# Dilated keys and values as one N=512 product with turned keys, and 11 rows for gate bias and final gain

## What was changed

One product makes dilated keys and values of the first two groups together, by token: x is stationary, 256 key and 256 value columns are moving (tiles `kv` for dilation 1, `kv4` for dilation 4). The keys are then turned by ten transposes and copied by ScalarE. Stages are placed behind other tiles. Gate biases and final gains come as one block of 11 rows, which ScalarE and VectorE split into high and low parts; a matmul with K=11 adds bias over root to each gate chunk, ScalarE reads the chunk from PSUM for the tanh, and two matmuls spread the final gains into two PSUM banks.

```diff
-for _kind, _own in (("sv", [("dq", 0, COLS, k) for k in range(0, KC, 2)]),
-                    ("dk", [("dq", 1, REST, 0), ("dq", 1, REST, 4), ("dk", 1, REST, 0), ("dk", 1, REST, 4)]),
-                    ("dv", [("dv", 1, REST, 0), ("dv", 1, REST, 4)])):
-    for _i, _k in enumerate(range(0, KC, 2)):
-        cut(_kind, 0, KC, row_blocks=(_k,))
-        if _i < len(_own):
-            _own_kind, _chunk, _width, _own_k = _own[_i]
-            cut(_own_kind, _chunk, KC, _width, (_own_k,))
+for _kind, _n, _width, _k in (
+        [tile for k in range(0, KC, 2) for tile in (("sv", 0, COLS, k), ("dq", 0, COLS, k))]
+        + [("kv", 0, COLS, 0), ("kv4", 0, COLS, 0), ("kv4", 0, COLS, 2), ("kv", 0, COLS, 2), ("kv4", 0, COLS, 4), ("kv4", 0, COLS, 6),
+           ("kv", 0, COLS, 4), ("dq", 1, REST, 0), ("dq", 1, REST, 4), ("kv", 0, COLS, 6)]
+        + [(kind, 1, REST, k) for kind in ("dk", "dv") for k in (0, 4)]):
+    cut(_kind, _n, KC, _width, (_k,))
...
-           ("dk", 0): ["dk1_0", "dk1_1", "dk4"], ("dv", 0): ["dv1_0", "dv1_1", "dv4"]}
-KV_END = LAST["dv", 0] + 1
+           ("kv", 0): [f"d{b}" for b in range(4)]}
+KV_END = LAST["dv", 1] + 1
+BANKS_FREE = LAST["kv", 0] + 1
...
+STAGES += [(27, "tk", 4), (27, "tk_", 4), (28, "tk", 0), (28, "tk_", 0), (29, "tk", 1), (29, "tk_", 1)]
...
+STAGES += [(LAST["cb", 1] + 3, "split_conv", 0), (35, "rows", 0), (37, "rows_", 0), (FIRST["c", 0] - 4, "gf", 0),
+           (FIRST["c", 0] - 3, "gf", 1)]
...
-                    sp.wait_ge(tile_done, KV_END)
-                    for b in range(2):
-                        sp.dma_start(brow[b][:], x["bgate"][b]).then_inc(brow_in[b], 16)
                     sp.wait_ge(kv_used, 8)
                     sp.dma_start(xtok[:], x["xtok"]).then_inc(xtok_in, 16)
                     sp.dma_start(bias[:].rearrange("p a b -> p (a b)"), x["bias"]).then_inc(bias_in, 16)
                     sp.dma_start(vwin[:], x["vwin"]).then_inc(vwin_in, 16)
-                if n == FIRST["out", 0] // 2 + RING:
-                    await_taken(sp, "slo")
-                    await_taken(sp, "lo")
-                    sp.wait_ge(gate_made, 6)
-                    sp.dma_start(gfin[:], x["gfin"]).then_inc(gfin_in, 16)
+                if n == KV_END // 2 + RING - 1:
+                    sp.wait_ge(tile_done, KV_END)
+                    sp.dma_start(rows[:], x["rows"]).then_inc(rows_in, 16)
...
+            def keys_turned(t):
+                key = f"tk{t}"
+                if t == 4:
+                    copy(k4T[:], wide(await_bank(act, key), 2, QUARTER)).then_inc(taken(key), 1)
+                else:
+                    copy(k1T[:, t, :], await_bank(act, key)[:, :]).then_inc(taken(key), 1)
...
+            def split_rows(_):
+
+                act.wait_ge(rows_in, 16)
+                copy(rows_split[:], rows[:]).then_inc(rows_high, 1)
+                act.wait_ge(rows_high, 1)
+                copy(rows[:], rows[:], scale=row_whole).then_inc(rows_high, 1)
+                act.wait_ge(root_made, 1)
+                copy(root_split[:, 3, :], root[:]).then_inc(root_made, 1)
...
             def gate(b, n):
 
-                await_taken(act, (f"g{b}", n))
+                src = await_chunk(act, (f"g{b}", n))[0:W, :]
                 if (b, n) == (0, 0):
                     act.wait_ge(v_out, 16)
-                nc.scalar.activation(tg[:, b, COLS * n:COLS * n + COLS], gate_in[:, n, :], ACT.Tanh, scale=0.5).then_inc(gate_made, 1)
+                    act.wait_ge(rows_made, 3)
+                nc.scalar.activation(tg[:, b, COLS * n:COLS * n + COLS], src, ACT.Tanh, scale=rs_half[:]).then_inc(
+                    taken((f"g{b}", n)), 1)
                 if (b, n) == (2, 1):
...
-                    elif key == "dk4":
-                        ins = tt(k4T[:], wide(src, 2, QUARTER), over(quarter(rs_slots), 2), ALU.mult)
-                    elif key == "dv4":
-                        ins = nc.vector.tensor_scalar(v4[:], src[:, 0:2 * P], rs[:, RC + 4:RC + 5], None, ALU.mult)
-                    elif chunk[0] == "dk":
-                        ins = tt(k1T[:, t, :], src[:, :], rs_slots, ALU.mult)
                     else:
-                        ins = tt(v1[:, 2 * t:2 * t + 2, :], wide(src, 2, 2 * P), along(rs[:, RC + 2 * t:RC + 2 * t + 2], 2 * P),
-                                 ALU.mult)
+                        await_bank(dve, "sz3")
+                        dve.wait_ge(own_k_made, 1)
+                        ins = nc.vector.tensor_scalar(kv1[:, t, :], src[:, :], rs[:, RC + t:RC + t + 1], None, ALU.mult)
                     ins.then_inc(taken(key), 1)
...
+                elif kind == "kv4":
+                    nc.vector.tensor_scalar(kv4[:], await_chunk(dve, chunk)[:, :], rs[:, RC + 4:RC + 5], None,
+                                            ALU.mult).then_inc(taken(chunk), 1)
...
-                    stt(gate_in[:, n, :], await_chunk(dve, chunk)[0:W, :], rs[0:W, RC + 5:RC + 6], brow[b][:, COLS * n:COLS * n + COLS],
-                        ALU.mult, ALU.add).then_inc(taken(chunk), 1)
...
-                    dve.wait_ge(gfin_in, 16)
-                    tt(y[:, cols], h[:, cols], gfin[:, cols], ALU.mult).then_inc(y_gain, 1)
+                    half = c0 // COLS
+                    dve.wait_ge(gains_made, half + 1)
+                    gains = bank["ZR"[half] + "0"][0:W, c0 - COLS * half:c0 - COLS * half + width]
+                    tt(y[:, cols], h[:, cols], gains, ALU.mult).then_inc(y_gain, 1)
...
+            def own_roots(_):
+
+                nc.vector.reciprocal(root[:], rs[0:ROWS, 0:W]).then_inc(root_made, 1)
+                nc.vector.tensor_scalar(rs_half[:], rs[0:W, RC + 5:RC + 6], 0.5, None, ALU.mult).then_inc(rows_made, 1)
+
+            def split_rows(_):
+
+                dve.wait_ge(root_made, 2)
+                roots = root_split[:, 3, :].bitcast(F32)
+                for b in range(3):
+                    link(nc.vector.tensor_scalar(root_part[:, b, :], root[:], root_whole[:, b:b + 1], None, ALU.mult))
+                    stt(root_split[:, b, :], roots, root_high[:, b:b + 1], root_part[:, b, :], ALU.mult,
+                        ALU.add).then_inc(root_made, 1)
+                dve.wait_ge(root_made, 5)
+                nc.vector.tensor_copy(root_split[:, 3, :], ones_at.to_broadcast([ROWS, W])).then_inc(rows_made, 1)
+                dve.wait_ge(rows_high, 2)
+                stt(rows_split[:], rows_split[:].bitcast(F32), row_high, rows[:], ALU.mult, ALU.add).then_inc(rows_made, 1)
 
             def mix_low(n):
                 key = f"tm{n}"
...
-                elif kind == "sv":
+                else:
                     ends = [three(to(b)[:, :], x_parts(kc, blocks[b]), w_parts(u, c0, COLS), first, last) for b in range(4)]
-                elif kind == "dk":
-                    ends = [three(to(t)[:, :], w_parts(u, c0 + P * t, P), x_parts(kc, slots), first, last) for t in range(2)]
-                    out = to(2)
-                    for t in range(2):
-                        ins = three(out[:, P * t:P * t + P], w_parts(u, c0 + P * (2 + t), P), x_parts(kc, fours),
-                                    first and t == 0, last and t == 1)
-                    ends.append(ins)
-                else:
-                    ends = []
-                    for b in range(4):
-                        out = to(b // 2) if b % 2 == 0 else out
-                        ins = three(out[:, 2 * P * (b % 2):2 * P * (b % 2) + 2 * P], x_parts(kc, blocks[b]),
-                                    w_parts(u, c0, 2 * P), first and b % 2 == 0, last and b % 2 == 1)
-                        if b % 2:
-                            ends.append(ins)
-                    ends.append(three(to(2)[:, 0:2 * P], x_parts(kc, fours), w_parts(u, c0 + 2 * P, 2 * P), first, last))
                 if last:
...
+                if kind == "kv4":
+                    for i in range(k):
+                        ins = three(bank_of(u)[:, :] if i == 0 else bank[SPOT[chunk_of(u)][0]][:, :], x_parts(k0 + i, fours),
+                                    w_parts(u, width * i, width), k0 + i == 0, k0 + i == KC - 1)
+                    ins.then_inc(tile_done, 1)
+                    return
...
+                if kind[0] == "g" and last:
+                    if (kind, n) == ("g0", 0):
+                        pe.wait_ge(rows_made, 3)
+                    ins = mm(out, root_split[:, int(kind[1]), :], rows_split[:, COLS * n:COLS * n + COLS], False, True)
...
+            def gains(n):
+
+                mm(open_bank(pe, f"gf{n}")[0:W, :], root_split[:, 3, :], rows_split[:, COLS * n:COLS * n + COLS], True,
+                   True).then_inc(gains_made, 1)
+
+            def turn_keys(t):
+
+                out = open_bank(pe, f"tk{t}")
+                if t == 4:
+                    await_taken(pe, ("kv4", 0))
+                    for j in range(2):
+                        ins = turn(out[:, P * j:P * j + P], kv4[:, P * j:P * j + P])
+                else:
```

(132 more changed lines are left out.)

13 lines of the change are left out of this document (2 added, 11 removed), and 8 rows, old and new, of the table STAGES.

## The program it belongs to

```python
D_MODEL = 1024; SEQ = 512; DEC_BATCH = 8; HEAD_DIM = 64; D_FF = 4096     # all float32
DIL_GROUPS = ((128, 1), (512, 4), (2048, 16))     # (window, dilation), 4 heads of 64 each

def in_projection(h, norm_g, w_in, b_gate):
    xn = rmsnorm(h, norm_g)
    parts = jnp.split(xn @ w_in, SPLIT_POINTS, axis=-1)
    gates = tuple(jax.nn.sigmoid(parts[9 + i] + b_gate[i]) for i in range(N_BRANCH))
    return parts[0:3], parts[3:6], parts[6:9], gates

def layer_prompt(h, p, rel_bias):
    conv_parts, sb_parts, dil_parts, gates = in_projection(h, norm_mix_g, w_in, b_gate)
    y_a, conv_rows = conv_mixer(conv_parts, zeros, conv_w, w_br_conv)
    y_b = sb_attention(q, k, v, pos, pos, b_sb).reshape(bsz, s, SB_W) @ w_br_sb
    qd, kd, vd = (a.reshape(bsz, s, DIL_HEADS, HEAD_DIM) for a in dil_parts)
    for g, (window, dil) in enumerate(DIL_GROUPS):     # queries see keys at multiples of dil
        o, lse = dilated_prompt_group(qd[:, :, heads], kd[:, :, heads], vd[:, :, heads], rel_bias[:, heads], dil)
    y_c = combine_groups(outs, lses, h.dtype).reshape(bsz, s, DIL_OUT) @ w_br_dil
    mixed = gates[0] * y_a + gates[1] * y_b + gates[2] * y_c
    h = h + mixed @ w_out
    hn = rmsnorm(h, norm_mlp_g)
    h = h + jnp.square(jax.nn.relu(hn @ w_up)) @ w_down
...
y_prompt = rmsnorm(h_p, norm_final_g)     # the sampled tokens go through the same layer with caches
```

## Where the time went without the edit

| what | value |
| --- | --- |
| time, median of 3 (lowest to highest) | 349.13 us (348.68 to 350.0) |
| profiled execution's own time; span on its slowest core | 349.33 us; 347.5 us |
| TensorE matmul busy | 332.8 us (96%) |
| VectorE busy | 250.3 us (72%) |
| ScalarE busy | 202.1 us (58%) |
| DMA | 98.10 MB, mean 282 GB/s |
| chain of work that ended last | PE 70%, DMA 11%, DVE 10%, ACT 3%, issue 3% |

### Its profile

How to read it: one execution, slowest core, us unless ns; L and a number is a source line. 1 busy time by engine, 2 the same in 40 slices (tenths; PEclk the granted TensorE clock), 3 DMA queues, 4 the chain that set the end, 5 groups by cost and what they waited for, 6 DMA issues and landing times.

```text
span 347.5 us, 5048 instructions; the slowest of 8 cores (344.4 to 347.5 us)
## 1 busy us (share of the span) xinstructions
PE 332.8 (96%) x1896; PEld 238.4 (69%) x1896; DVE 250.3 (72%) x332; ACT 202.1 (58%) x309; POOL 64.3 (19%) x78
## 2 busy tenths in 40 slices
PE   7999999999999999999978999998999999999992
PEld 7777677778898887999644755454455555655891
DVE  1489993678598742668499586897798878856772
ACT  3679643458464633645179665664687777646551
POOL 3008704447000570035600000000000000000000
PEclk9999999999999999999999999999999999999999
DMA  7999999979999699899999879999999999999940
GB/s 171 298 329 333 308 272 317 242 237 197 290 230 276 196 264 251 217 266 252 333 334 311 256 278 324 328 315 330 349 343 346 332 342 341 319 304 348 328 150 31
DMA packets 18509, 98.10 MB, mean 282 GB/s; under 512 B 2971, under 2 KB 3303, under 8 KB 9381
## 3 DMA queue, kind: packets, MB, share of 16 engines
q1 hardware_dynamic: 14117, 83.38, 75.9%
q0 software_dynamic: 3776, 13.89, 14.8%
q10 hardware_dynamic: 592, 0.51, 0.5%
HBM read 96.82 MB, written 6.44 MB: 297 GB/s over the span
## 4 chain that ended last, share of the span: by engine, by line
PE 70%; DMA 11%; DVE 10%; ACT 3%; issue 3%; SPq 0%; DVEq 0%; ACTq 0%
PE bankM L1401 40%; PE bankB L1401 22%; DMA ring<-in_w_dram 11%; DVE rlow L1048 5%; PE bankR L1401 3%; PE bankZ L1401 3%; ACT whi L720 2%; PE bankB L1404 1%; DVE mix L1048 1%; PE bankR L1404 1%; DVE mtmp L1051 1%; DVE h L1048 1%; DVE sample_sum_of L1051 0%; ACT L944 0%; DVE pw L1288 0%
## 5 line engine op out<-in xcount | busy, mean ns | idle before, releaser
L1048 DVE TENSOR_TENSOR rlow<-ring,whi 128x1024 fp32r<-128x1024 f32 (+3 forms) x141 | 155.4, 1132 | 44.0 <-ACT whi L720 41.6
L720 ACT ACTIVATE whi<-ring 128x1024 fp32r<-128x1024 f32 (+3 forms) x141 | 133.7, 977 | 57.2 <-DMA ring<-in_w_dram 40.9
L1401 PE MATMUL bankM<-whi,xm 128*66 128x512 f32 (+1 forms) x154 | 48.6, 379 | 0.9 <-DVE rlow L1048 0.9
L1401 PE MATMUL bankM<-whi,hgs 128*66 128x512 f32 x112 | 40.1, 416 | 0.9 <-DVE hgs L1048 0.9
L1401 PE MATMUL bankM<-whi,hids 128*66 128x256 f32 (+1 forms) x168 | 39.2, 323 | 1.3 <-DVE rlow L1048 1.3
L1401 PEld LDWEIGHTS bankM<-whi,xm 128*66 128x66 f32 x154 | 20.7, 136 | 14.8 <-DVE rlow L1048 3.0
L621 POOL DMA_INDIRECT kv<-in_kpool_dram,offs x16 | 21.7, 1357 | 43.9 <-DVE offs L1139 22.7
L1401 PE MATMUL bankM<-rlow,xm 128*66 128x512 f32 (+1 forms) x77 | 27.8, 361 | 0.0
L1401 PEld LDWEIGHTS bankM<-whi,hids 128*66 128x66 f32 x168 | 21.9, 136 | 8.4 <-DVE rlow L1048 2.8
L1401 PE MATMUL bankM<-rlow,hids 128*66 128x256 f32 (+1 forms) x84 | 26.7, 318 | 0.0
L1401 PE MATMUL bankB<-whi,xsh 128*128 128x256 f32 (+1 forms) x72 | 26.0, 361 | 0.0
(11 more groups left out here) (271 smaller groups left out, 538.3 us busy)
## 6 DMA issues: line engine op xcount, KB each, us to landing
ring<-in_w_dram SPq DMA_DIRECT2D x71, 1024.0 KB, 10.0
ring<-in_w_dram SPq DMA_DIRECT2D x5, 512.0 KB, 12.0
xr<-in_x_dram SPq DMA_DIRECT2D x8, 257.0 KB, 10.1
out_win_k_dram<-in_win_k_dram POOLq DMA_DIRECT2D x3, 534.0 KB
out_win_v_dram<-in_win_v_dram POOLq DMA_DIRECT2D x3, 534.0 KB
brow<-in_bgate_dram SPq DMA_DIRECT2D x3, 264.0 KB
bias<-in_bias_dram SPq DMA_DIRECT2D x1, 704.0 KB, 15.9
ring<-in_w_dram SPq DMA_DIRECT2D x2, 256.0 KB, 6.1
```

What stands on the lines that cost most here:

```text
L720: return nc.scalar.activation(out, in_, ACT.Copy, **kw)
L1048: return nc.vector.tensor_tensor(out, a, b, op)
L1401: return nc.tensor.matmul(out, lhsT, rhs, start=start, stop=stop, **kw)
```

## Timing with the edit

New time over old: 1.0093, so slower.

| what | before | after |
| --- | --- | --- |
| median of all executions of one call | 349.5 us | 353.41 us |
| ratio, after to before, 95% interval | | 1.0093 [1.0068, 1.0118] |
| profiled execution's own time; span on its slowest core | 349.33; 347.5 us | 351.32; 349.5 us |

The kernel became 0.9% slower, about 3.3 us. Some executions of most kernels here were disturbed; medians contain them, while ratios, profiles and times given singly do not.

A forecast was written before the change was run, and what follows sets the result against it. TensorE was taken to set the pace up to about 138 us, and the weight stream to be near its limit after that. The sum was 349.1 - 3.3 - 2.5 = 343.3 us, range 339.5 to 348.0.

The forecast's parts named there:

- one or two: TensorE before 138 us: of 4.7 us saved, one or two us lost to waits for turned keys and packed stick-breaking stages.
- wide products save more than the transposes cost: Dilated keys and values, eight row blocks: 5.8 us less for wide matmuls, 1.1 us more for ten transposes, leaving 4.7 us.
- the gate matmuls with the rows: Gate stage: six added matmuls of N=512 at 0.233 us add 1.4 us to TensorE, mostly under the weight stream.
- The sum's 3.3 us: First of two amounts taken off 349.1 us to reach 343.3 us; the other is 2.5 us.
- the 2.5 us that the lighter stream was to give: Weight stream: 1.05 MB of gate biases and final gain not loaded, 3.1 to 3.8 us, perhaps two thirds of it kept.
- both savings: Whole kernel: 3.3 us and, from fewer loads in the weight stream, 2.5 us, both subtracted from 349.1 us.
- The way to the other side: TensorE stalls by more than the 4.7 us saved, weights hide the rest: 351.5 us; chance of a slower kernel 0.06.

## Looking back

### Why the prediction was wrong

The forecast was 343.3 us, 6 us faster. The kernel was 0.9% slower, ratio 1.0093 [1.0068, 1.0118].

- **The cause of the slowdown.** TensorE stood 4.02 us on the slowest core (3.3 to 4.5 on all eight) in front of the product with the third block of paged values (values of the sampled token, which GpSimd fetches in four blocks into two buffers), and then worked at the lower clock: granted 0.66 on average from 131 to 141 us, 1.94 us for a product that takes 1.06. The change had moved the product with the first block from 115.1 to 120.3 us, and only that product frees the buffer for the third block; the fetch needs 13 us (asked for at 121.4, there at 134.4 us), and wider tiles bring TensorE to it 1.4 us sooner. With the first two value products run earlier and all else of the change kept, the ratio was 0.9983 [0.9947, 1.0019]; with those products run later in the kernel before, and nothing of the change, it was 1.0128 [1.0071, 1.0185].
- **The step that failed** is "one or two" us lost to new waits, put down to turned keys and moved stick-breaking stages. On one core, the last convolution tile starts at 167.7 us in the whole change and at 160.4 with the value products early: 7.3 us. About 4.0 of that is standing; the rest is mostly the lower clock. From 100 to 170 us TensorE stood 0.4 us or longer on any core for nothing but this fetch, and not for turned keys. The prediction looked at engines that wait for each other and not at a DMA whose issue hangs on a stage that the diff had moved.
- **A wait on TensorE can cost more than its length.** A pair of convolution matmuls took 0.54 us soon behind the wait and 0.29 us a few us later; these are the two levels of the clock. The Trainium skill, page "TensorE: Matmul & The Clock Gate", section "Part 1: The HAM clock gate", says that the array's clock has two levels, 1.2 and 2.4 GHz, and goes to the lower one when the array has been idle. The trace agrees: the clock fell behind the wait on all eight cores.
- **Right: that wide products save more than the transposes cost.** Forecast were 5.8 us less for the products and 1.1 us more for the transposes, 4.7 us net. Twelve matmuls of N=512 did take 2.75 us. With the value products early, the convolution starts at 131.5 us instead of 138.3 in the kernel before, on the same core; 1.06 us of that is a value product that was moved behind it, and at the first gate matmul 5.6 us are left. The 0.9 us beyond the forecast were not taken apart.
- **A second step was wrong: the gate matmuls with the rows, 1.4 us and mostly under the stream.** The sum's 3.3 us is 4.7 less 1.4, which has room for the one or two us of new waits or for these matmuls, but not for both. There are eight, with the two for the final gains, and one behind a gate chunk costs 0.52 us, not 0.233. With the copies of the window caches left out, so that TensorE has no wait of 0.4 us or more in the gate stage, it takes 43.9 us from the first gate matmul to the first branch matmul without the change and 48.6 us with it. So the 2.5 us that the lighter stream was to give were not gained: the 11 rows alone, put into the kernel before, gave 1.0009 [0.9978, 1.004]. The first branch matmul moved from 214.6 to 216.7 us, as waits went while work came, and MLP down gave back 0.9 us.
- **A third: that both savings add up at the end.** With the value products early, TensorE was 5.6 us ahead at the first gate matmul, but then stood 2.28 us for gate weights at 170 us, with DMA full and the clock down, did the row matmuls, and started the branches at 214.8 us, where the kernel before does at 214.6. With the copies of the window caches left out of both kernels, that wait vanished, and the change with early value products was 0.9% faster than the kernel without it (0.9839 against 0.9929 of before). So a gain exists; with the copies in place the row matmuls (4.7 of the 5.9 us lost by then) take most of it, and waits and lower clock the rest.
- The way to the other side was 351.5 us, by stalls of TensorE on turned keys, split rows or stick-breaking stages moved closer together. It came out close in time, and the stall is in a stick-breaking stage; but what TensorE waited for was a DMA, which the prediction did not name, and a slower kernel had a chance of only 0.06.

### What to carry to other kernels

Before a stage is moved in a program order, list what its end releases: a double-buffered fetch starts when its buffer comes free, so the distance between the stage that frees and the stage that reads must stay above the fetch's time, here 11 to 14 us. Making the tiles between them shorter cuts that distance as surely as moving the stages. Price an added matmul where it will stand, not from a run of its like: here one came to 0.52 us instead of 0.233. And where a full weight stream follows, time saved ahead of it can be lost again to waits for weights.

### What was not expected of the hardware

- The length of a wait did not tell whether the lower clock followed at once. In the kernel before with late value products, a wait of 1.97 us on one core was followed by a product of 1.94 us instead of 1.06, while on another a wait of 2.10 us was followed by one of 1.06 us and the granted clock stayed at 1.00. In the kernel after, waits of 3.3 to 4.2 us on three cores were followed by a product at full speed, and the clock fell only behind it.
- One block of values, four indirect DMAs, took 13 us from its release to its landing in the kernel after, of which 4 to 5 us were GpSimd's issues one after another (0.95 to 1.3 us each, 0.27 us between them) and 9 us the last transfer. In the kernel before with late value products it was 11 us, with single issues of up to 1.85 us.
